# Attention stage of a hybrid encoder layer: exponentials interleaved with the high parts of turned probabilities, and a maximum moved behind two low parts

## The diff under test

On ScalarE, for tiles 2 to 7, the four exponentials of a tile no longer run in a row: the first is issued, then the high part of the next turn, the second and third, the next high part, then the fourth. The wait for the maximum stands ahead of the first only. On VectorE the list is now walked with False: the maximum of tile 2 comes behind the low parts 0 and 1 of head 0, and the split of the up-projection's weights (`uv_split`) moves from behind the scaling of tile 1 to behind that maximum. TensorE's order is the same.

```diff
+    AFTER = ((0,), (1, 2), (3,))
...
-            def exps(n):
-                act.wait_ge(top_done, n + 1)
-                if n == 0:
-                    act.wait_ge(consts, 4)
-                reached(act, turned, PAIRS * ((n - SLOTS) // OWN_TILES + 1))
-                for g in range(GROUPS):
+            def exps(n, groups):
+                if groups[0] == 0:
+                    act.wait_ge(top_done, n + 1)
+                    if n == 0:
+                        act.wait_ge(consts, 4)
+                    reached(act, turned, PAIRS * ((n - SLOTS) // OWN_TILES + 1))
+                for g in groups:
...
+            after = []
             for kind, n, p in order(False):
-                if kind == "scores":
-                    exps(n)
+                if kind == "scores" and n >= OWN_TILES:
+                    exps(n, AFTER[0])
+                    after = [(n, groups) for groups in AFTER[1:]]
+                elif kind == "scores":
+                    exps(n, range(GROUPS))
...
                 elif kind == "turn":
                     high(n, p)
+                    if after:
+                        exps(*after.pop(0))
...
-            for kind, n, p in order(True):
+            for kind, n, p in order(False):
                 if kind == "scores":
                     maximum(n)
...
+                    elif n == 2:
+                        uv_split()
                 elif kind == "rescale":
                     rescale(n)
-                    if n == 1:
-                        uv_split()
```

## What the kernel has to compute

```python
s = (jnp.einsum('bqhd,bkhd->bhqk', q_nope[:, q0:q1], k_nope[:, :q1])
     + jnp.einsum('bqhd,bkd->bhqk', q_rope[:, q0:q1], k_rope[:, :q1])).astype(jnp.float32) * scale
mask = frame_chunk[None, :q1] <= frame_chunk[q0:q1, None]
prob = jax.nn.softmax(jnp.where(mask, s, -jnp.inf), axis=-1).astype(v.dtype)
outs.append(jnp.einsum('bhqk,bkhd->bqhd', prob, v[:, :q1]))
```

## Where the time went without the edit

| | before |
|---|---|
| median time (3 runs) | 985.5 us (985.32 to 986.55) |
| profiled execution: time, span | 984.24 us, 982.5 us |
| PE busy | 885.7 us (90%) |
| DVE busy | 623.7 us (63%) |
| ACT busy | 472.1 us (48%) |
| 600 to 606 us: PE, DVE, ACT busy | 3.13, 5.85, 2.32 us |
| 606 to 631 us: PE, DVE, ACT busy, granted clock | 23.54, 9.96, 8.25 us, 0.93 |
| 681 to 706 us: PE, DVE, ACT busy, granted clock | 22.02, 10.23, 7.64 us, 1.00 |

### One profiled run, no edit

The page is one execution under the profiler, slowest core; times in us unless marked ns, Lnnn a source line. Parts: engine busy times, 40 slices in busy tenths (PEclk is TensorE's granted clock), DMA queues, the critical chain, the costliest instruction groups (busy, mean ns, idle before and its releaser), DMA issues. The chain is left out here.

```text
span 982.5 us, 15313 instructions; the slowest of 8 cores (972.7 to 982.5 us)
## 1 busy us (share of the span) xinstructions
PE 885.7 (90%) x5442; PEld 770.3 (78%) x5442; DVE 623.7 (63%) x1256; ACT 472.1 (48%) x1053; POOL 267.8 (27%) x564
## 2 busy tenths in 40 slices
PE   5997979989998999988986868989878999999986
PEld 4775768778886878877986757888867999998875
DVE  3684658756886678776767867444359555554473
ACT  4565645644555464565524545232355444444331
POOL 3900365255553445546650220000000000000001
PEclk9998989999999999998998979999989999999999
DMA  7436312431225222333135161000065755666501
GB/s 196 126 108 199 102 58 61 137 117 46 79 59 132 75 63 80 75 85 121 39 102 100 43 199 38 1 1 1 1 196 197 246 187 185 223 183 192 184 0 43
DMA packets 52533, 105.11 MB, mean 107 GB/s; under 512 B 22249, under 2 KB 23017, under 8 KB 52073
## 3 DMA queue, kind: packets, MB, share of 16 engines
q1 hardware_dynamic: 44522, 75.29, 26.2%
q10 hardware_dynamic: 7936, 28.84, 10.0%
HBM read 93.10 MB, written 9.44 MB: 104 GB/s over the span
## 5 line engine op out<-in xcount | busy, mean ns | idle before, releaser
L699 PE MATMUL pre_h<-pre_x_hi,pre_w_lo 128*128 128x512 f32 (+1 forms) x440 | 186.5, 424 | 19.9 <-DVE pre_x_lo L1334 9.1
L700 PE MATMUL pre_h<-pre_x_lo,pre_w_hi 128*128 128x512 f32 (+1 forms) x440 | 167.4, 380 | 0.0
L701 PE MATMUL pre_h<-pre_x_hi,pre_w_hi 128*128 128x512 f32 (+1 forms) x440 | 167.2, 380 | 0.0
L2433 DVE TENSOR_TENSOR tail_w_lo<-early_w_raw,tail_w_hi 128x1024 fp32r<-128x1024 f32 x84 | 101.6, 1223 | 62.0 <-ACT tail_w_hi L2352 62.0
L2352 ACT ACTIVATE tail_w_hi<-early_w_raw 128x1024 fp32r<-128x1024 f32 x84 | 87.7, 1056 | 59.5 <-PE tail_low_ps L2294 29.7
L699 PEld LDWEIGHTS pre_h<-pre_x_hi,pre_w_lo 128*128 128x128 f32 x440 | 85.7, 195 | 38.7 <-DVE pre_x_lo L1334 10.6
L1338 DVE TENSOR_TENSOR pre_w_lo<-pre_w_raw,pre_w_hi 128x1024 fp32r<-128x1024 f32 x55 | 73.6, 1339 | 63.2 <-ACT pre_w_hi L1022 63.0
L2292 PE MATMUL tail_low_ps<-tail_xT_hi,tail_w_lo 128*128 128x256 f32 x352 | 100.4, 285 | 1.2 <-DVE tail_xT_lo L2486 1.2
L2293 PE MATMUL tail_low_ps<-tail_xT_lo,tail_w_hi 128*128 128x256 f32 x352 | 100.3, 285 | 0.0
L2294 PE MATMUL tail_low_ps<-tail_xT_hi,tail_w_hi 128*128 128x256 f32 x352 | 100.3, 285 | 0.0
L701 PEld LDWEIGHTS pre_h<-pre_x_hi,pre_w_hi 128*128 128x128 f32 x440 | 85.1, 193 | 16.7
(11 more groups left out here) (409 smaller groups left out, 1989.8 us busy)
## 6 DMA issues: line engine op xcount, KB each, us to landing
early_w_raw<-w_tail SPq DMA_DIRECT2D x84, 512.0 KB, 4.3
pre_w_raw<-w_in ACTq DMA_DIRECT2D x50, 512.0 KB, 4.2
pre_x_raw<-xT SPq DMA_DIRECT2D x32, 256.0 KB, 5.5
scratch_blocks_L<-pre_L SPq DMA_DIRECT2D x12, 256.0 KB, 2.3
pre_w_raw<-w_in SPq DMA_DIRECT2D x5, 512.0 KB, 7.4
scratch_hT<-pre_lat_out SPq DMA_DIRECT2D x8, 256.0 KB, 4.6
lt_kv_raw<-scratch_hT SPq DMA_DIRECT2D x4, 512.0 KB, 6.5
tail_affine<-affine SPq DMA_DIRECT2D x2, 1024.0 KB, 8.2
```

Of the source, the lines that this page charges most:

```text
L699: pe.matmul(acc, w_lo[:, slot, ws], x_hi[:, k, cols], start=(k == 0), stop=False)
L700: pe.matmul(acc, w_hi[:, slot, ws], x_lo[:, k, cols], start=False, stop=False)
L701: op = pe.matmul(acc, w_hi[:, slot, ws], x_hi[:, k, cols], start=False, stop=(k == KD - 1))
L2433: dve.tensor_tensor(w_lo[:, u % RING], w_raw[:, u % RAW], w_hi[:, u % RING].bitcast(F32), ALU.subtract).then_inc(w_lo_done, 1)
```

## Forecast, written ahead of the run

TensorE was taken to bound the attention stage, mostly losing time waiting for low parts. Gains of 1.7 and 6.8 us less 1.0 us sum to 7.5 us, taken as 6.5 us: 979.0 us, range 976.5 to 982.5.

## Timing with the edit

New time over old: 0.9924, so faster.

The kernel takes 977.49 us (median of 7 runs, 973.31 to 981.26) where the kernel before, timed beside it, takes 985.78 us: 8.3 us less. The ratio is 0.9924, with a 95% interval of 0.9898 to 0.9949, so the gain is clear of the noise. Runs that fell into a disturbed state are left out of every ratio here; the medians include all runs.

What follows compares the result with a forecast made beforehand.

Steps and rivals of the forecast that it cites:

- What TensorE loses is mostly one wait, for low parts, 9.7 us in six pieces: Attention stage: six times TensorE waits before a pair of values for VectorE's low part, 9.7 us, 2.9 before the first.
- The first pair starts 2.0 us earlier: First pair of values: VectorE can subtract at 602.7 instead of 604.65, so the pair starts about 2.0 us earlier.
- A new wait of about 1.5 us before the third pair, which still starts 1.7 us earlier because it was held back before as well: Third pair: later maximum, first exponential and weight split delay its low part some 1.5 us; it still starts 1.7 us earlier.
- The five later waits, 6.8 us, go: Later tiles: with one exponential ahead of the high part, low parts end before TensorE asks; 6.8 us of waits go.
- The later scaling gives 1.0 us back, 0.3 us at each of three tiles: Tiles 3, 5 and 7: the last exponential ends 1.1 us later; scaling may hold the next head's turns 0.3 us each.
- Sum 7.5 us, of which one more is taken off because some waits may only move: 979.0 us: Whole kernel: 1.7 + 6.8 - 1.0 = 7.5 us, taken as 6.5 us because some waits may only move.
- The way to a slower kernel: new waits of about 1.5 us at all six tiles: Third pairs or next turns: later maximum and scaling add 9 us of waits against 7.5 won, 987 us; chance of slower 0.05.

## Afterwards

### Why the prediction was right, and where a step was off

The main cause of the gain is ScalarE's interleaving. TensorE cannot multiply a turned pair of probabilities with the values until ScalarE has copied its high part and VectorE has subtracted the low part. Before, that copy stood behind four exponentials, and TensorE waited about 1.4 us before a pair of values at each of five tiles, 6.8 us in all. With only ScalarE's exponentials interleaved and VectorE's old order kept, these waits are gone and the attention stage, first turn to last up-projection, is 6.9 us shorter (115.1 to 108.2 us, at the same fall of the clock). With the whole change it is 106.3 us.

Of the 8.8 us, then, 6.9 are ScalarE's. Another 1.5 us are a stretch of lower clock behind the first wait: the kernel before, with nothing but throw-away matmuls added to keep TensorE busy in that wait, saved them by itself (113.6 us). With only the interleaving, the clock still fell on five of eight cores, and with VectorE's new order beside it on none. The last 0.4 us or so are what VectorE's new order saves of waits (106.7 us without it on the cores whose clock did not fall, 106.3 us with it).

Point by point:

- *What TensorE loses is mostly one wait, for low parts, 9.7 us in six pieces.* Right as to the waits, which fell to 2.3 us; the 1.5 us of lower clock behind the first of them stood in no term. In the kernel before, the turn at tile 3 was written by 623.9 us, and its high part ran at 625.82 us, once the last of four exponentials was issued: ScalarE kept to program order. The Trainium skill, page "TensorE: Matmul & The Clock Gate", section "Architectural detail: the array is 16× 32×32, not 1× 128×128", calls the queues of ScalarE and VectorE strictly first in, first out. For ScalarE this trace agrees.
- *The first pair starts 2.0 us earlier.* Right in size: it came 3.91 us after the first turn and comes after 2.01 us. It was put down to the weight split and the third maximum together; moving the maximum was enough. With the whole change, but the split back in its old place ahead of the turns, VectorE still waited 0.71 us for the first high part, and the stage took the same 106.3 us.
- *A new wait of about 1.5 us before the third pair, which still starts 1.7 us earlier because it was held back before as well.* The wait measured 1.32 us, the gain 1.88 us (9.21 to 7.33 us after the first turn). That the size came right was mostly luck. Before, the third pair waited for nothing; what held it back was the lower clock ahead of it, which the prediction did not name. With TensorE kept busy in the first wait and nothing else changed, the clock stayed up and the third pair came after 7.64 us: 1.57 of the 1.88 us were the lower clock, and 0.31 us the waits. Of the reasons given for the new wait, the weight split was not one: the wait was as long without it there (1.31 us).
- *The five later waits, 6.8 us, go.* Right: none is left, and with the interleaving alone the stage is 6.9 us shorter, what the later scaling takes back included.
- *The later scaling gives 1.0 us back, 0.3 us at each of three tiles.* Too large: the weight loads of the turns wait three times for 0.2 us at most, 0.5 us in all.
- *Sum 7.5 us, of which one more is taken off because some waits may only move: 979.0 us.* This deduction is the step that failed. Beside the new wait already in the sum, none of that size appeared. The 1.9 us at the third pair and the 6.9 us of the interleaving make up the stage's 8.8 us; the kernel gave 8.3 us, so 977.49 us lies 1.5 us below the forecast and inside its range of 976.5 to 982.5.
- *The way to a slower kernel: new waits of about 1.5 us at all six tiles.* It came at one tile only. But VectorE's new order without the interleaving did make the kernel slower, by 0.34% (interval 0.13 to 0.56%): the later maximum leaves the third pair behind four exponentials (3.22 us of wait), and on seven of eight cores the clock falls around that wait.

What stays open: why the clock falls at a wait on one core and not on another, when the wait is the same.

### What to carry to other kernels

When an engine serves two chains in program order, look at what a short, awaited instruction stands behind: four exponentials of some 0.65 us each, issued in a row because they belong together, cost a wait of 1.4 us a tile that one in front of it did not. Two reorderings that seem to attack the same wait need not be worth their sum, or even the same sign: moving a maximum back pays here only once the exponentials it feeds are no longer in the way. And count a TensorE wait together with the clock behind it, but as separate terms.

### What the runs showed of the hardware

With only the exponentials interleaved, after the same wait of 2.87 us before the first pair, the granted clock fell to the lower level on five cores and stayed up on three; the fall cost 1.5 us of stage (108.2 against 106.7 us). In the kernel before it fell behind that wait on all eight. In the kernel before, filling that wait with 22 matmuls whose results are thrown away kept the clock at 1.00 there on all eight cores and took 1.5 us off the stage on seven; the kernel's ratio was 0.9986 (0.9973 to 1.0), not clear of the noise. The Trainium skill, page "TensorE: Matmul & The Clock Gate", section "What's actually happening", says that the throttled state is the default and that activity releases it. The run with the throw-away matmuls fits that: work whose results nobody needs kept the clock up. In the kernel with the whole change, waits of 0.97 and 1.32 us stood in the same place, and the clock stayed at 1.00 on all eight cores to the end of the stage. Short waits alone did not keep the clock up everywhere, though: on the eighth core with the throw-away matmuls the clock fell late in the stage, where the longest wait near it was 1.4 us, and the stage took 115.2 us.
